# A fused transformer block with 32 experts: places of 128, 64 or 32 rows for an expert, an earlier first expert, and first weights loaded in 2 MB transfers

### Which function is being tuned?

```python
logits = (xt @ w_router + b_router).astype(jnp.float32)      # xt: 256 x 1024
top_val, top_idx = lax.top_k(logits, TOP_K)                  # 4 of 32
gates = jax.nn.softmax(top_val, axis=-1)
...
def expert_block(args):                                      # w1[e]: 1024 x 2048, w2[e]: 1024 x 1024
    xblk, e = args
    gu = xblk @ w1[e] + b1[e]
    g, up = gu[:, :D_FF], gu[:, D_FF:]
    g = jnp.minimum(g, SWIGLU_LIMIT)
    up = jnp.clip(up, -SWIGLU_LIMIT, SWIGLU_LIMIT)
    act = (up + 1.0) * g * jax.nn.sigmoid(SWIGLU_ALPHA * g)
    return act @ w2[e] + b2[e]
...
out = jnp.zeros((t, d), yb.dtype).at[buf_tok].add(yb * buf_w[:, None].astype(yb.dtype))
```

### Which lines change?

Places have 128, 64 or 32 rows: 5, 15 and 12 of them. A place of 32 rows uses four column tiles of TensorE, each with 256 columns of the weights, and half the columns in what follows. Rows are gathered for groups of up to four experts. Expert 0 is gathered from the unordered positions, ahead of the ordering; its `up` does both halves for each piece of weights (in four PSUM banks) and so is done with a piece at once; the sums that start from the second bias come after it. The first weights come in transfers of two slots, in which a partition gets two rows in a row (16 KB), so the gather takes every second column of the rows.

```diff
-CAP_BIG, CAP_SMALL = P, P // 2
+CAP = {"B": P, "H": P // 2, "Q": P // 4}
...
+GATHERS = ["B", "QQHH", "HHH", "QBQ", "HHH", "QBQ", "HHH", "QBQ", "HHH", "QBQ", "HQQ"]
+KIND = "".join(GATHERS)
...
             if which == "in":
-                return w_exp_in[0][e, k * P:(k + 1) * P, :].rearrange("o p n -> (o p) n")
+                return w_exp_in[0][e, k * P:(k + 2) * P, :].rearrange("o (p j) n -> (o p) (j n)", j=2)
...
             def load(n, e):
                 _, which, k = LOADS[n]
+                if which == "in":
+                    if k % 2:
+                        return
+                    if n >= SLOTS:
+                        sp.wait_ge(*freed(n - SLOTS))
+                        sp.wait_ge(*freed(n + 1 - SLOTS))
+                    s = SLOT_AT[n % SLOTS]
+                    assert SLOT_AT[(n + 1) % SLOTS] == s + 1
+                    sp.dma_start(ring_w[:, s:s + 2, :].rearrange("p s n -> p (s n)"), moe_source(e, which, k)
+                                 ).then_inc(w_in_sem[n % SLOTS], 16)
+                    return
...
+            def h2_part(a, k):
+                first = 2 * P * (k // 2) + k % 2
+                return h2[:, a, first:2 * P * (k // 2 + 1):2]
...
             pe.wait_ge(rg_ready, 1)
             for a in range(TT):
                 mm = pe.transpose(bank[2][0:2 * NE, a * P:(a + 1) * P], rg[:, a, :], ident)
             mm.then_inc(rg_turned, 1)
+            for n in range(FIRST_ROUNDS):
+                gather(n, bank[4 + n])
             pe.wait_ge(pos_ready, 1)
...
                 for k in range(8):
                     w, free = arrived(p, "in", k)
                     for b in range(2):
...
+                        else:
+                            for n in range(4):
+                                mm = pe.matmul(bank[0][32 * n:32 * n + 32, 256 * b:256 * b + 256], rows[:, k, :],
+                                               w[:, FF * b + 256 * n:FF * b + 256 * n + 256], start=k == 0 and b == 0, stop=False,
+                                               tile_position=(0, 32 * n), skip_group_check=True)
...
+            def up_first():
+
+                pe.wait_ge(perm_read, 1)
+                pe.wait_ge(xe_in, THROUGH[0])
+                pe.wait_ge(pos_ready, 1)
+                for k in range(8):
+                    w, free = arrived(0, "in", k)
+                    for h in range(2):
+                        for b in range(2):
+                            mm = pe.matmul(bank[2 * h + b], xe[:, 0, k, 0:P], w[:, FF * b + 512 * h:FF * b + 512 * h + 512],
+                                           start=k == 0, stop=False, skip_group_check=True)
+                    mm.then_inc(free, 1)
...
-            for n in range(FIRST_ROUNDS):
-                if n >= 4:
-                    pe.wait_ge(xe_in, n - 1)
-                if n == 0:
-                    pe.wait_ge(route_ready, 1)
-                gather(n, bank[(0, 1, 2, 3, 2, 3)[n]])
...
             for p in range(NE):
-                up(p, 0)
+                if p == 0:
+                    up_first()
+                    begin_sums()
+                else:
+                    up(p, 0)
...
-                if is_big(p):
+                if is_big(p) and p:
                     up(p, 1)
```

More of the change, by code:

```diff
@@ L49 @@
 N_HOT = 2 * T - 1
-C_N = C_HOT + N_HOT
+C_QUART = C_HOT + N_HOT
+C_N = C_QUART + 2 * P
 MIX = ["sc1a", "sc1b", "sh1a", "sh1b", "u", "gt1a", "q", "gt1b", "k", "sh2a", "v", "sh2b", "ga0", "ga1",
@@ L61 @@
 PW = 4096
[L63 to L66, removed]
+GATHERS = ["B", "QQHH", "HHH", "QBQ", "HHH", "QBQ", "HHH", "QBQ", "HHH", "QBQ", "HQQ"]
+KIND = "".join(GATHERS)
+FIRST_OF = [sum(map(len, GATHERS[:g])) for g in range(len(GATHERS) + 1)]
+GROUP_OF = [g for g, kinds in enumerate(GATHERS) for _ in kinds]
+assert len(KIND) == NE and KIND[0] == "B"
+WIDTH = [sum(CAP[k] for k in kinds) for kinds in GATHERS]
+COLUMN = [sum(CAP[KIND[q]] for q in range(FIRST_OF[GROUP_OF[p]], FIRST_OF[GROUP_OF[p] + 1])
+              if "BHQ".index(KIND[q]) < "BHQ".index(KIND[p]) or (KIND[q] == KIND[p] and q < p)) for p in range(NE)]
+XE_W = max(WIDTH)
+BY_SIZE = [p for kind in "BHQ" for p in range(NE) if KIND[p] == kind]
+N_BIG, N_HALF = KIND.count("B"), KIND.count("H")
 SLOTS = 14
@@ L69, with parts @@
 SLOT_AT = [8, 9, 10, 11, 2, 3, 4, 5, 6, 7, 0, 1, 12, 13]
-ROUNDS = [(True, 0, r) for r in range(2)] + [(False, 0, r) for r in range(4)]
+def parts(g):
+    n = 512 // WIDTH[g]
+    return [(g, k, n) for k in range(0, KD, n)]
+ROUNDS = parts(0)
 FIRST_ROUNDS = len(ROUNDS)
 ROUNDS_AT = {p: [] for p in range(NE)}
[L75 to L89, removed]
+for g in range(len(GATHERS) - 1):
+    n = -(-len(parts(g + 1)) // len(GATHERS[g]))
+    for t in range(len(GATHERS[g])):
+        ROUNDS_AT[FIRST_OF[g] + t] = parts(g + 1)[n * t:n * t + n]
+        ROUNDS += ROUNDS_AT[FIRST_OF[g] + t]
+THROUGH = [sum(r[0] <= g for r in ROUNDS) for g in range(len(GATHERS))]
+CHUNK = [sum(2 if q == "B" else 1 for q in KIND[:p]) for p in range(NE + 1)]
 LOADS = [(0, "in", k) for k in range(8)] + [(0, "out", k) for k in range(4)] + [(1, "in", k) for k in range(8)]
@@ L144, in constants @@
     c[:, C_E] = np.arange(P) % NE
-    c[:, C_RANK + np.array(BIG + tuple(SMALL))] = np.arange(NE)
+    c[:, C_RANK + np.array(BY_SIZE)] = np.arange(NE)
     c[:, C_DIAG:C_DIAG + NE] = (np.arange(P)[:, None] % NE) == e[None, :]
     c[:, C_HALF:C_HALF + P] = (np.arange(P)[:, None] // 64) == (np.arange(P)[None, :] // 64)
+    for i in range(2):
+        c[:, C_QUART + i * P:C_QUART + (i + 1) * P] = (
+            2 * (np.arange(P)[:, None] // 64) + i == np.arange(P)[None, :] // 32)
     return c
@@ L394, in slot_w, with arrivals @@
             return ring_w[:, SLOT_AT[s], :]
+        def arrivals(n):
+            s = n % SLOTS
+            return 16 * sum(m % SLOTS == s and not (LOADS[m][1] == "in" and LOADS[m][2] % 2) for m in range(n + 1))
         def freed(n):
@@ L404, in is_big, with act_width, acc @@
         def is_big(p):
-            return p in BIG
-        def xe_of(p):
-            if is_big(p):
[L410 to L415, removed]
+            return KIND[p] == "B"
+        def act_width(p):
+            return 256 if KIND[p] == "Q" else 512
+        def acc(a, n):
+            return bank[4 + n][:, a * 256:(a + 1) * 256]
         def by_tile(v):
@@ L547, in _ @@
                     e = bass.ds(sp.value_load(order[0:1, bass.ds(f, 1)], min_val=0, max_val=NE - 1), 1)
-                    for s in range(12):
-                        which, k = ("in", s) if s < 8 else ("out", s - 8)
-                        sp.dma_start(slot_w(s), moe_source(e, which, k)).then_inc(w_in_sem[s], 16)
+                    for s in range(0, 8, 2):
+                        at = SLOT_AT[s]
+                        sp.dma_start(ring_w[:, at:at + 2, :].rearrange("p s n -> p (s n)"), moe_source(e, "in", s)
+                                     ).then_inc(w_in_sem[s], 16)
+                    for s in range(8, 12):
+                        sp.dma_start(slot_w(s), moe_source(e, "out", s - 8)).then_inc(w_in_sem[s], 16)
             for a in range(TT):
@@ L912, in _, with gather @@
             pe.matmul(bank[3][:, 2 * NE:3 * NE], ones, msk[:, 1, :], start=False, stop=True).then_inc(rank_done, 1)
+            def h2_part(a, k):
+                first = 2 * P * (k // 2) + k % 2
+                return h2[:, a, first:2 * P * (k // 2 + 1):2]
+            def gather(n, out_b):
+                g, k0, k_n = ROUNDS[n]
+                pe.wait_ge(pick_ready, g + 1)
+                w = WIDTH[g]
+                for j in range(k_n):
+                    k = k0 + j
+                    for a in range(TT):
+                        mm = pe.matmul(out_b[:, j * w:(j + 1) * w], h2_part(a, k), pick[:, g % 2, a, 0:w],
+                                       start=a == 0, stop=a == TT - 1)
+                mm.then_inc(gathered, 1)
             pe.wait_ge(rg_ready, 1)
@@ L929, in _, with begin_sums @@
             pe.wait_ge(over_ready, 1)
[L930 to L946, removed]
+            pe.matmul(bank[6][0:1, 0:2], over, ones[:, 0:2], start=True, stop=True).then_inc(over_done, 1)
+            def begin_sums():
+                for a in range(TT):
+                    for n in range(4):
+                        pe.matmul(acc(a, n), rgT[NE:2 * NE, a * P:(a + 1) * P], b2all[:, 256 * n:256 * n + 256],
+                                  start=a == 0, stop=False, skip_group_check=True)
             left = [None]
@@ L967, in up @@
                     pe.wait_ge(y_copied, p - 1)
-                n = BIG.index(p) if is_big(p) else TRIO_OF[p][0]
-                pe.wait_ge(xe_in, rounds_through(is_big(p), n))
-                xe = xe_of(p)
+                g = GROUP_OF[p]
+                pe.wait_ge(xe_in, THROUGH[g])
+                rows = xe[:, g % 2, :, COLUMN[p]:COLUMN[p] + CAP[KIND[p]]]
                 for k in range(8):
@@ L974, in up @@
                         if is_big(p):
```

(148 more changed lines are left out.)

112 lines of the change are left out of this document (58 added, 54 removed).

### What did one profiled run look like?

One profiled execution on the slowest core, in us unless ns is written; L12 is line 12 of the kernel. 1 busy time (PEld: TensorE's weight loads), 2 busy tenths in 40 slices (PEclk: granted clock), 3 DMA queues, 4 the chain that ended last, 5 costly groups with the idle time before them and its releaser, 6 DMA issues.

```text
span 1417.6 us, 13387 instructions
## 1 busy us (share of the span) xinstructions
PE 1284.0 (91%) x5189; PEld 594.2 (42%) x5189; DVE 388.4 (27%) x676; ACT 154.8 (11%) x309; POOL 148.4 (10%) x198
## 2 busy tenths in 40 slices
PE   4756789998799999999999999999999999999886
PEld 2544366774544343434343444344333333233222
DVE  6799887622302001001101110101111100101002
ACT  2000002212100100101011101100101100011001
POOL 5575661001100000000000000000000000000000
PEclk9987789999599999999999999999999999999999
DMA  9824435674124998998799699969999999999995
GB/s 326 308 73 156 186 132 177 246 306 202 60 115 192 411 427 360 427 426 368 306 427 426 263 389 427 426 240 426 427 426 427 427 426 426 427 427 427 426 427 246
DMA packets 88822, 466.73 MB, mean 329 GB/s; under 512 B 12435, under 2 KB 13544, under 8 KB 39604
## 3 DMA queue, kind: packets, MB, share of 16 engines
q1 hardware_dynamic: 81648, 459.72, 78.6%
q0 software_dynamic: 1712, 4.98, 1.1%
q10 hardware_dynamic: 5396, 1.14, 0.4%
HBM read 464.75 MB, written 3.16 MB: 330 GB/s over the span
## 4 chain that ended last, share of the span: by engine, by line
PE 67%; SPq 14%; DVE 11%; POOL 3%; issue 2%; DMA 2%; ACT 1%; DVEq 0%; POOLq 0%; ACTq 0%
PE psum L979 19%; SPq L521 13%; PE psum L1019 10%; PE psum L975 10%; PE psum L712 6%; PE psum L1017 5%; PE psum L944 4%; DVE work L1416 3%; PE psum L1044 3%; PE psum L725 2%; DMA ring_w<-in_w_exp_out 2%; PE psum L987 1%; PE psum L1040 1%; PE psum L998 1%; DVE work L1501 1%
## 5 line engine op out<-in xcount | busy, mean ns | idle before, releaser
L979 PE MATMUL psum<-ring_w,xe_s 128*64 128x512 f32 x1728 | 382.0, 595 | 12.2 <-DMA ring_w<-in_w_exp_in 10.8
L979 PEld LDWEIGHTS psum<-ring_w,xe_s 128*64 128x64 f32 x1728 | 119.4, 137 | 271.2 <-issue 231.1
L1686 DVE TENSOR_SCALAR row_a<-psum 128x512 f32<-128x512 f32 x37 | 25.6, 692 | 698.4 <-PE psum L987 698.4
L1019 PE MATMUL psum<-ring_w,aT 128*64 128x512 f32 x864 | 205.9, 603 | 6.1 <-DMA ring_w<-in_w_exp_out 5.8
L975 PE MATMUL psum<-ring_w,xe_b 128*128 128x512 f32 x320 | 141.9, 602 | 0.0
L712 PE MATMUL psum<-hT,ring 128*128 128x256 f32 x448 | 109.3, 404 | 7.4 <-DMA ring<-in_w_in 7.4
L573 POOL TENSOR_SCALAR small<-small 128x1 f32<-128x1 f32 x8 | 1.5, 189 | 1065.4 <-ACT row_g L1322 1040.7
L712 PEld LDWEIGHTS psum<-hT,ring 128*128 128x128 f32 x448 | 89.2, 203 | 26.5 <-issue 13.7
L1019 PEld LDWEIGHTS psum<-ring_w,aT 128*64 128x64 f32 x864 | 54.3, 136 | 106.4 <-issue 97.9
L975 PEld LDWEIGHTS psum<-ring_w,xe_b 128*128 128x128 f32 x320 | 61.1, 193 | 76.4 <-issue 76.4
L1273 ACT ACTIVATE row_b<-row_a 128x512 f32<-128x512 f32 x37 | 23.3, 630 | 551.4 <-DVE row_a L1686 551.4
(11 more groups left out here) (276 smaller groups left out, 918.5 us busy)
## 6 DMA issues: line engine op xcount, KB each, us to landing
ring_w<-in_w_exp_in SPq DMA_DIRECT2D x256, 1024.0 KB, 19.2
ring_w<-in_w_exp_out SPq DMA_DIRECT2D x128, 1024.0 KB, 22.3
ring<-in_w_ada SPq DMA_DIRECT2D x12, 2048.0 KB, 14.5
ring<-in_w_in SPq DMA_DIRECT2D x8, 2048.0 KB, 10.6
ring<-in_w_out SPq DMA_DIRECT2D x2, 2048.0 KB, 10.5
ring<-in_w_glu SPq DMA_DIRECT2D x1, 2048.0 KB, 8.3
ring<-in_w_att_out SPq DMA_DIRECT2D x1, 2048.0 KB, 7.7
ring<-in_w_ssm_out SPq DMA_DIRECT2D x1, 2048.0 KB, 12.3
```

The source lines that it names most:

```text
L979: mm = pe.matmul(bank[b][64 * n:64 * n + 64, :], xe[:, k, :], w[:, FF * b + 512 * n:FF * b + 512 * n + 512], start=k == 0, stop=False, til ...
L1019: mm = pe.matmul(bank[2][64 * n:64 * n + 64, :], lhs[:, 64 * (s // 2):64 * (s // 2) + 64], rhs, start=first, stop=last, tile_position=(0, ...
L1686: ts(g_c, bank[0], LIMIT, None, ALU.min).then_inc(g_ready, 1)
```

### How long did it take before?

| | before |
|---|---|
| time, median of 3 runs | 1419.57 us (1419.33 to 1420.69) |
| the profiled execution's own time | 1419.41 us |
| its span | 1417.6 us |
| TensorE busy | 1284.0 us (91%) |
| VectorE, ScalarE, GpSimd busy | 388.4, 154.8, 148.4 us |
| moved by DMA | 466.73 MB, mean 329 GB/s |
| loads of first weights | 256 of 1024 KB |
| loads of second weights | 128 of 1024 KB |
| chain that ended last | PE 67%, SyncE queue 14%, VectorE 11% |

### What was predicted before the run?

Weight loads bound almost throughout: pause until 430 us, 889 us for 380 MB, some 3 us for each of four large experts (1331), tail about 14, 2 from span to time (1347), clock 3: 1350 us, range 1326 to 1384.

### Did it help?

The edit saved 2.7% of the run time.

The changed kernel takes 1381.67 us (median of 4 runs, 1378.52 to 1382.96) beside 1419.45 us before: a ratio of 0.9731, 95% interval 0.9712 to 0.9751, 38 us less. The forecast was 1350 us with a range of 1326 to 1384; the measured time lies inside it, 2 us from its upper end.

The account below looks back on a forecast made before the run.

Parts of the forecast that it names:

- the loads become the bound almost throughout: Over the experts: a cycle of six takes TensorE about 165 us against 177 us of loads.
- frees weights as it goes, so loads restart near 382: Start of the experts: expert 0 skips the 10.45 us of gathers; loads restart near 382 us, before the change at 413.35.
- then pause until the first second-product, about 430, with 22 MB loaded: After the restart: loads stand still until expert 0's second product, about 430 us, with 22 MB loaded by then.
- Four large experts cost some 3 us each: At four large experts: load time lost, some 3 us each, on top of 889 us for the remaining 380 MB.
- Longer rows in the transfers I price at nothing, since the queues are already full at 427 GB/s: Weight loads: longer rows in the transfers gain nothing, as the queues already run full at 427 GB/s.
- The tail: End of the kernel: the tail of 15.6 us shrinks to about 14.
- A lower granted clock on the sparser TensorE I give 3 us: TensorE with less work: a lower granted clock costs 3 us, taking the forecast from 1347 to 1350 us.
- the forecast's 889: Loads after the pause at about 430 us: the remaining 380 MB take 889 us, large-expert costs not included.

### Why was the prediction right on the direction and too low by 32 us?

The main cause of the gain is the places of 32 rows. With them taken back and all else of the change kept, the kernel took 1420.92 us, as long as before to 0.2%; with them 1381.67 us. In the kernel before, TensorE was busy 906 of the 932 us between 470 us and the last weights, and the loads, held up by slots that it gave back late, averaged 402 GB/s. With twelve experts at half the width TensorE needs 793 us in 895, waits 95 us for weights, and the loads average 416 GB/s. The prediction had this mechanism, and said rightly that the loads become the bound almost throughout. It had 70 us for the whole change and 38 were measured. The range held by 2 us only: nearly all the misses below went one way, and none hid another.

- **That expert 0 "frees weights as it goes, so loads restart near 382": right on the trace (378 us), and worth nothing by itself.** With expert 0's first product put back to two passes the loads restarted at 393.6 us and the kernel took 1379.17 us, the same. Loads that restart sooner only reach sooner the slots that still hold expert 0's second weights.
- **That they "then pause until the first second-product, about 430, with 22 MB loaded": the step that failed most, by some 17 us.** The forecast named no terms for the 430. The second product began at 437.5 us, and since a 2 MB transfer needs two of its pieces, the loads went on only at 447. In front of it stand, among others, the four gathers for the next experts: 32 products, which at the pace of the old gathers (64 in 10.45 us) make 5 us. They took 14, since they take turns with one PSUM bank and the granted clock was 0.50, the lower of its two levels (1.2 GHz), from 410 to 430 us. It fell while TensorE, busy without a break from 380 us on, did 16 small products over 32 rows that stand ahead of the gathers (the sums that start from the second bias). With the gathers moved ahead of these sums, each into its own bank, they ran at a clock of 1.00 in 5.5 us, the clock fell at 415 us during the sums, the second product began 8.3 us sooner and the time fell to 1374.39 us. So the fall came with the sums and not with the gathers; that the sums cause it is not shown, since no run left them out.
- **"Four large experts cost some 3 us each": mis-sized, near 5 each.** A place of 128 rows takes its first weights in two passes, and between the passes no slot comes free; with 2 MB transfers the loads lost 19 us there in sum, with 1 MB transfers 10.
- **"Longer rows in the transfers I price at nothing, since the queues are already full at 427 GB/s": wrong twice.** Full queues didn't keep one rate, and the transfers weren't free. The changed kernel moved 425 GB/s with full queues, since the change had shifted the ring of weights by 128 bytes; moved back, it took 1373.07 us, 8.6 less. Going back to 1 MB transfers as well gave 1366.04 us: the 2 MB transfers cost 7.0 us net, by the coarser wait for free slots (19 against 10 us lost at the large experts, 5 us more after expert 0).
- **The tail** was given 14 us and took 15.0. The forecast read 15.6 for it before; by the trace it was 15.1, so it hardly shrank.
- **"A lower granted clock on the sparser TensorE I give 3 us": not shown.** The clock was 0.97 between 470 us and the last landing, where it was 1.00 before, but TensorE was waiting for loads there and no run shows what the clock cost.

Three of these make up the miss: 17 us at the start, 7 at the large experts (19 against 12), and some 8 by the rate. From 447 us on the last 380 MB took 918 us; without the 19 at the large experts that is 899, 10 more than the forecast's 889, and the 3 us that it gave to the clock cover a part of it.

Rows that start 128 bytes off a multiple of 256 in a partition came more slowly: 421 against 427 GB/s in rows of 8 KB, 1.4%, and 4 ns more for a packet, of 309 for 8 KB and of 611 for 16 KB. Only these two places were measured. The Trainium skill, "DMA: Bandwidth & Descriptors", section "How a descriptor splits into AXI transactions", says that a transaction has to start at a 256-byte boundary, so that a descriptor which doesn't start at one pays beats for bytes it doesn't use. By its figures (an estimate) a row of 8 KB at this shift costs 260 beats in place of 256, 1.6%, and a row of 16 KB half that share; the traces agree with both (1.4%, 0.9% for the mix of 16 KB and 8 KB rows, 429 to 425, and the same 4 ns for either length). The page speaks of bytes fetched; here the place written to was off the boundary, and that it is split the same way is inferred from this agreement.

### What carries over to other kernels?

Compute and loads were nearly level here (TensorE busy 906 of 932 us, loads at 402 of the 427 GB/s they reach), and the gain was what the loads stopped waiting for. In such a kernel find the wait that ends last (here slots that the first expert's second product gives back), and price the chain up to it, at the clock granted there, rather than the first moment at which loads can restart. Larger transfers wait for larger holes: in this ring of 14 slots, pairs nearly doubled the standstill at the large experts (10 to 19 us in sum) and outweighed a rate that was 0.5% higher. And after any change to the tables ahead of a large buffer look at where the buffer now starts; 128 bytes were worth 8.6 to 12.7 us of 1380.

### What did the runs show that was not expected?

- The start of the destination in a partition changed the rate of full queues: with the ring at byte 51968 rows of 8 KB came at 427 GB/s, at byte 52096 at 421, with a DMA share of 1.01 in both. The share of busy time doesn't show it, only GB/s does.
- Rows of 16 KB for two thirds of the bytes make 429 GB/s out of 427.
- The granted clock stood at 0.50 for 20 us although TensorE had been busy without a break from 380 to 410 us, and doubled the gathers that fell into it (2.93 us each; 1.46 us later on). It fell during small sums over 32 rows, from 406.79 us on; with the gathers moved ahead of the sums the gathers ran at 1.00, and the clock fell during the sums again, at 415 us.
